# Layer 1's conditioning: partition sums folded on VectorE before TensorE finishes them

## The chip, the core and the metric

The kernel runs on one core of a Trainium2 chip. The metric is the device time of one execution in microseconds. TensorE (PE) does matrix products, with its weight loads shown apart (PEld), VectorE (DVE) and ScalarE (ACT) do elementwise work, GpSimd (POOL) a little of it, and SyncE (SP) issues most of the DMAs.

## The reference

One step of a two-layer backbone (D = 2048, 128 context tokens and 256 latent tokens, float32). Each layer is modulated by vectors that come from two conditioning vectors, one for each of the two groups of tokens:

```
mods = split(silu(cvec) @ w_ada[l] + b_ada[l], 6)        # 2048 x 12288 per layer
h = rms_norm(x, g_pre1) * (1 + sc1) + sh1
x = x + g1 * rms_norm(mixers(h @ w_in) @ w_out, g_post1)
h = rms_norm(x, g_pre2) * (1 + sc2) + sh2
x = x + g2 * rms_norm(square(relu(h @ w_mlp1)) @ w_mlp2, g_post2)
```

The change concerns only the first line, for layer 1: 12288 results for each of two vectors.

## The kernel before

Weights stream from HBM in pieces of 512 KB into four slots (`raw`). ScalarE rounds each piece to its high part `w_hi` (L544), VectorE subtracts to get the low part `w_lo` (L816, `w_low`), and TensorE takes three products for each tile: high by high, low by high, high by low. Four pieces are a quad. A semaphore (`lo_ready`) tells TensorE and the DMA queue that a piece's low part is done; SP loads the next piece into a slot when the slot's low part is done.

The MLP of layer 0 is eight chunks of eight quads, a loop over seven and then the last chunk written out with the layer's closing stage. Quads k = 0 to 3 are the up projection (`mlp_up`, products on L1345, 24 matmuls of 384 columns for one piece), quads 4 to 7 the down projection (`unit_all`, L1353, 18 matmuls of 512 columns for one piece, whose sums VectorE adds into `facc` on L1269, `add_acc`). The matmuls of the next quad may overwrite a bank only when its add is done.

Beside this, layer 1's conditioning is computed in the same loop. VectorE multiplies pieces of `w_ada` by a column of `cond` and adds them up in `ada_sums`, 128 partitions by 2 groups by 512 columns (`ada_products`, L1256 for the first and L1258 for the rest, four instructions for one piece). It does so during k = 0, 1, 2 and 4, 5, 6. Two blocks b (even, then odd) fill one set of sums, so that there are three sets in a chunk. What is left is the sum over the 128 partitions. TensorE does it in `turn_sums` (L1459): for each of 4 column tiles and 2 groups a matmul with 128 columns of `ada_sums` as weights and a column of ones, which each run as two instructions. Results land in PSUM bank `BANK_ADA`, and VectorE adds the bias (`wide_mods`, L832).

The order is written out by hand. `turn_sums` stands in TensorE's stream in quads 2, 5 and 7, after the second piece (`WIDE_TURN`, `j == 1`). The products of the odd block that it needs stand on VectorE in quads 1, 4 and 6, as the last thing of the quad (j = 3); in quads 4 and 6 the adds and another piece's products stand right ahead of them. The first products of the next even block wait on VectorE until the turn has read the old sums:

```
if begin:
    dve.wait_ge(ada_turned, ch * 3 + (ADA_BLOCKS + b // 2))
```

In layer 0's own conditioning TensorE multiplies by `cond` directly (L1429, weights of 32 columns, results in four groups of 32 PSUM partitions), and `ada_turn` (L1439) uses `sel`, which GpSimd builds at the start (L437, L440).

Of the kernel before, what the change touches and what calls it, by code (L numbers as in the profile page):

```python
# [31 lines left out]
F32 = mybir.dt.float32  # L32
F32R = mybir.dt.float32r
ALU = mybir.AluOpType
ACT = mybir.ActivationFunctionType
AX_X = mybir.AxisListType.X

P = 128
# [3 lines left out]
TOK = CTX + LAT  # L42
# [18 lines left out]
NC = 512  # L61
# [10 lines left out]
ADA_BLOCKS = 6 * D // UC  # L72
# [21 lines left out]
BANK_ACC, BANK_ADA = 4, 7  # L94
MOD = 256
# [18 lines left out]
def place(n):  # L114

    return (n + 2) % 4
# [24 lines left out]
def backbone(nc, x_prompt, x_sample, cache_k, cache_v, c, c_ctx, w_ada, b_ada, g_pre1, g_post1, g_pre2,  # L141
# [3 lines left out]
    with ctx:  # L145
        def sem(name):
            return ctx.enter_context(nc.semaphore(name))


        base = -(-nc.sbuf_base // 32) * 32  # L150
# [4 lines left out]
        def at(name, shape, dt, offset):  # L155
            return nc.alloc_sbuf_tensor_at(name, [P, *shape], dt, offset=base + offset)

        def new(name, shape, dt=F32):
            size = 4
            for n in shape:  # L160
                size *= n
            t = at(name, shape, dt, top[0])
            top[0] += -(-size // 32) * 32
            assert top[0] <= arena_bytes, (name, top[0], arena_bytes)
            return t
# [4 lines left out]
        z_at = top[0]  # L170
# [8 lines left out]
        ada_raw = new("ada_raw", [SLOTS, 4, UC])  # L179
        ident = new("ident", [P])  # L180
        ones = new("ones", [P])
        sel = new("sel", [2])
        cond = new("cond", [DT, 32])
        mods = new("mods", [DEPTH, 6 * DT, 2])
        sums_at = top[0]
        ada_sums = new("ada_sums", [2, NC])
# [7 lines left out]
        coef = new("coef", [4, DT, 2])  # L194
        sinks = new("sinks", [DEPTH, HEADS])
        nsinks = new("nsinks", [DEPTH, HEADS])
        row_max = new("row_max", [2, 2])
        nbias = new("nbias", [2, 2])
        sink_in = new("sink_in", [2, 2])
        sink_e = new("sink_e", [2, 2])  # L200
        row_sum = new("row_sum", [2, 2])
        rden = new("rden", [2, 2])


        def t_off(n):
            return t_at + 4 * n
# [25 lines left out]
        vt = at("vt", [4, 256], F32, z_at + 4 * (16 * TOK + 2048))  # L232
        facc = at("facc", [4, TT, NC], F32, z_at)
        gated = at("gated", [TT, NC], F32, z_at + 4 * 20 * TOK)
        junk = at("junk", [2, NC], F32, z_at + 4 * 16 * TOK)
        stats_at = z_at + 4 * (19 * TOK + 256)
        ss_f = at("ss_f", [TT, 4], F32, stats_at)
# [11 lines left out]
        ps = ctx.enter_context(nc.psum_tensor("ps", [P, 8, 512], F32))  # L249


        def sems(names):
            return [sem(n) for n in names.split()]
# [9 lines left out]
        xt_ready, full_act, full_dve, norm_hi, norm_lo, norm_lo_pool = sems(  # L263
            "xt_ready full_act full_dve norm_hi norm_lo norm_lo_pool")
        x0_squared, x0_var, x0_std, x0_ready = sems("x0_squared x0_var x0_std x0_ready")
        ada_used, ada_copied, ada_turned, mods_ready = sems("ada_used ada_copied ada_turned mods_ready")
        rows_landed, sinks_landed, consts_ready = sems("rows_landed sinks_landed consts_ready")
        prompt_landed, sample_landed = sems("prompt_landed sample_landed")
        rows_turned, cond_raw, cond_sig, cond_ready, x_turned, x_copied = sems(
# [15 lines left out]
        dve_chain, pool_chain = sems("dve_chain pool_chain")  # L285
# [11 lines left out]
        def wide(w, j):  # L297

            return w[:, j % 4, :, :].rearrange("p a b -> p (a b)").rearrange("p (k n) -> p k n", k=2)
# [4 lines left out]
        block = ctx.enter_context(nc.Block())  # L304
# [126 lines left out]
        def _(pool):  # L431
            chain = Chain(pool, pool_chain)
# [1 line left out]
            nc.gpsimd.memset(ones[:, :], 1.0).then_inc(consts_ready, 1)  # L434
            nc.gpsimd.memset(cond[:, :, :], 0.0).then_inc(consts_ready, 1)
            chain.link(nc.gpsimd.memset(ident[:, :], 0.0))
            chain.link(nc.gpsimd.memset(sel[:, :], 0.0))  # L437

            for i in range(4):
                chain.link(nc.gpsimd.affine_select(out=sel[:, :], in_=sel[:, :], compare_op=ALU.not_equal, fill=1.0,  # L440
                                                   base=-32 * i, pattern=[[-1, 2]], channel_multiplier=1))
            nc.gpsimd.affine_select(out=ident[:, :], in_=ident[:, :], compare_op=ALU.not_equal, fill=1.0, base=0,
                                    pattern=[[-1, P]], channel_multiplier=1).then_inc(consts_ready, 1)

# [11 lines left out]
            for layer in range(DEPTH):  # L456
# [13 lines left out]
                for i in range(2):  # L470
                    nc.gpsimd.affine_select(out=masks[:, i, :], in_=masks[:, i, :], compare_op=ALU.is_ge,
                                            fill=-1e30 / SCALE, base=0, pattern=[[2 * i - 1, P]],
                                            channel_multiplier=1 - 2 * i).then_inc(masks_ready, 1)
# [10 lines left out]
                for g, w in enumerate(POOL_WINDOWS):  # L484
                    here, there, span = pool_a[:, g, :], pool_b[:, 0:POOL_PAD], 1
                    while span < w:
                        n = POOL_PAD - 2 * span + 1
# [318 lines left out]
        def _(dve):  # L806
            chain = Chain(dve, dve_chain)
# [156 lines left out]
            for g in range(2):  # L964
                last = nc.vector.tensor_tensor(cond[:, :, g], cond_t[:, 0, DT * g:DT * g + DT], cond_t[:, 1, DT * g:DT * g + DT], ALU.mult)
# [22 lines left out]
            with dve.Fori(0, 8) as i:  # L988
# [5 lines left out]
                    out=coef[:, 0, bass.ds(i * 2, 2), :], in0=mods[:, 0, bass.ds(i * 2 + SC1, 2), :], scalar=1.0,  # L994
                    in1=pa[:, 0, bass.ds(i * 2 + G_PRE1, 2)].unsqueeze(2).to_broadcast([P, 2, 2]), op0=ALU.add, op1=ALU.mult))
                for t in range(2):
                    for g, a, b in GROUPS:
                        last = nc.vector.tensor_scalar(full[:, bass.ds(i * 2 + t, 1), a:b], full[:, bass.ds(i * 2 + t, 1), a:b],
                                                       coef[:, 0, bass.ds(i * 2 + t, 1), g], mods[:, 0, bass.ds(i * 2 + t, 1), g],
                                                       ALU.mult, ALU.add)  # L1000
# [6 lines left out]
            for layer in range(DEPTH):  # L1007
# [110 lines left out]
                for a in range(2):  # L1118
                    for b in range(2):
                        last = nc.vector.tensor_copy(kdv[64 * b:64 * b + 64, :, a, TOK:512],  # L1120
                                                     ps[64 * a:64 * a + 64, 6, 0:256].rearrange("p (t n) -> p t n", n=P))
# [119 lines left out]
                def ada_products(ch, b, j, mark0):  # L1241

                    n, k0 = ch * 6 + (ADA_BLOCKS + b), mark0 + 3 * (4 * b + j)
                    begin = b % 2 == 0 and j == 0
                    dve.wait_ge(ada_landed[j], 16 * (n + 1))
                    if begin:
                        dve.wait_ge(ada_turned, ch * 3 + (ADA_BLOCKS + b // 2))
                    for o in range(4):
                        k, g = divmod(o, 2)
                        out, src, by = ada_sums[:, g, :], wide(ada_raw, j)[:, k, :], cond[:, 8 * (b % 2) + 2 * j + k, g:g + 1]  # L1250
                        if o >= 2:
                            dve.wait_ge(dve_chain, k0 + (o - 1))
                        elif not begin:
                            dve.wait_ge(*((ada_used, 4 * n + j) if o else (dve_chain, k0)))
                        if begin and k == 0:
                            op = nc.vector.tensor_scalar(out, src, by, None, ALU.mult)  # L1256
                        else:
                            op = nc.vector.scalar_tensor_tensor(out=out, in0=src, scalar=by, in1=out, op0=ALU.mult, op1=ALU.add)  # L1258
                        op.then_inc(ada_used if o == 3 else dve_chain, 1)

                def add_acc(ch, n, t):
                    i = ch * 12 + (84 * layer + 3 * n + t)
                    if t < 2:
                        dve.wait_ge(acc_done, ch * 8 + (56 * layer + 2 * n + t + 1))
                    else:
                        dve.wait_ge(unit_used, ch * (4 * Q_CHUNK) + 4 * quad(layer, Q_MLP + 4 + n) + 4)
                    dve.wait_ge(acc_added, i + 3)
                    dst = facc[:, place(n), t, :]
                    nc.vector.tensor_tensor(dst, dst, ps[:, BANK_ACC + t, :], ALU.add).then_inc(acc_added, 1)  # L1269
# [21 lines left out]
                r, ch = 2 * layer + 1, CHUNKS - 1  # L1291
# [46 lines left out]
        def _(pe):  # L1338
# [113 lines left out]

            def turn_sums(block):

                pe.wait_ge(ada_used, block * 8 + (4 * ADA_BLOCKS + 8))
                pe.wait_ge(mods_ready, block + ADA_BLOCKS)
                for t in range(4):
                    for g in range(2):
                        last = nc.tensor.matmul(ps[:, BANK_ADA, MOD + 2 * t + g:MOD + 2 * t + g + 1], ada_sums[:, g, P * t:P * t + P],  # L1459
                                                ones[:, 0:1], start=True, stop=True)  # L1460
                last.then_inc(ada_turned, 1)

            def two_blocks(q, b, ada=None, ready=None, after=None):
# [15 lines left out]
            for m in range(4):  # L1479
                for j in range(4):  # L1480
                    ada_unit(m, j)
                if m == 0:
                    pe.wait_ge(rows_landed, 16 * 10 * DEPTH)
                    for layer in range(DEPTH):
                        for i, n in enumerate((ROWS_A, 96, 124)):
                            last = nc.tensor.transpose(ps[:, layer, P * i:P * i + n], rows[0:n, 3 * layer + i, :], ident[0:n, 0:n])
                    last.then_inc(rows_turned, 1)
                for g in range(3 * m, 3 * m + 3):
                    b, j = divmod(g, 4)
# [3 lines left out]
                    for t in range(4):  # L1493
                        last = nc.tensor.transpose(ps[:, 2 + g % 2, P * t:P * t + P], facc[:, place(j), b, P * t:P * t + P], ident[:, :])
# [7 lines left out]
            for layer in range(DEPTH):  # L1502
# [28 lines left out]
                for i in range(2):  # L1531
# [3 lines left out]
                    last = nc.tensor.transpose(ps[:, 5, 256 + P * i:256 + P * i + P], z[:, K0 + i, 0:P], ident[:, :])  # L1535
# [10 lines left out]
                for i in range(2):  # L1546
                    last = nc.tensor.transpose(ps[:, 6, P * i:P * i + P], ck[:, P * i:P * i + P], ident[:, :])
# [3 lines left out]
                for t in range(4):  # L1551
                    pe.wait_ge(pool_done, 4 * layer + t + 1)
                    for k in range(4):
                        last = nc.tensor.matmul(ps[:, t, 0:TOK], pw_w[:, k, P * t:P * t + P], act_in[:, k, :], start=k == 0, stop=k == 3)
# [142 lines left out]
                ch, r = CHUNKS - 1, 2 * layer + 1  # L1697
# [66 lines left out]
```

## Time and profile before

| | |
|---|---|
| median of 3 runs | 3445.2 us (3444.2 to 3446.15) |
| the profiled execution | 3445.5 us, of which its span is 3443.7 us |
| granted TensorE clock, mean | 0.963 |
| busy: PE, DVE, ACT, POOL | 95%, 59%, 33%, 7% |

Times in rows are microseconds from the start of the span. Matmuls overlap in the pipeline: the time from one start to the next, not the duration, is what one costs in a stream. "[0.34 <-DVE ...]" says how long the engine sat idle before the instruction and what released it. The granted clock is 1.00 at 2.4 GHz and 0.50 at 1.2 GHz.

### The profile page before, as it was taken

Reading aid. Unit: us, or ns where it says so; the run is one execution under the profiler, and the core shown is the slowest. Engines: PE = TensorE matmul, PEld = TensorE weight load, DVE = VectorE, ACT = ScalarE, POOL = GpSimd, SP = SyncE. Lnnn points to the kernel's source line nnn. Section 1 sums busy time; section 2 is a strip of 40 time slices with the busy share of each in tenths; the row PEclk is TensorE's granted clock in tenths of the full one; section 3 lists DMA queues with packets and bytes.
Section 4 is the critical chain, followed back from the end, with each engine's and each line's share of the span. In section 5 each row is a group of like instructions: output and inputs, shape, how many; then the busy total and the mean of one; then the engine's idle time right before and its main releaser. Section 6 shows DMA issues by size and latency. Waiting matters only on the chain.

```text
span 3443.7 us, 49102 instructions
## 1 busy us (share of the span) xinstructions
PE 3254.4 (95%) x17787; PEld 2834.7 (82%) x17787; DVE 2046.8 (59%) x2936; ACT 1119.5 (33%) x1567; POOL 233.3 (7%) x233
## 2 busy tenths in 40 slices
PE   5899899979999999999996998997999999999998
PEld 2587656778988989989885996676899898898997
DVE  1347665487788778887878496745333333333334
ACT  2122333342323323233234323434333332332332
POOL 0002033020000000000001031402000000000000
PEclk7799999989999999999998999998999999999999
DMA  9965477456666676656662442222444444444442
GB/s 298 292 205 186 145 244 241 141 165 215 212 213 207 192 226 212 216 192 210 219 194 82 133 125 74 68 92 80 129 127 122 131 125 128 127 123 133 128 127 93
DMA packets 430228, 566.00 MB, mean 164 GB/s; under 512 B 17689, under 2 KB 296849, under 8 KB 429745
## 3 DMA queue, kind: packets, MB, share of 16 engines
q1 hardware_dynamic: 427840, 560.02, 51.8%
q0 software_dynamic: 1344, 4.33, 0.4%
q8 instruction: 63, 1.03, 0.1%
q10 hardware_dynamic: 944, 0.32, 0.0%
q14 instruction: 37, 0.30, 0.0%
HBM read 560.93 MB, written 3.67 MB: 164 GB/s over the span
## 4 chain that ended last, share of the span: by engine, by line
PE 79%; DVE 10%; issue 4%; ACT 3%; DMA 3%; SPq 1%; DVEq 0%; ACTq 0%
PE ps L1345 37%; PE ps L1353 33%; PE ps L1429 2%; DVE conv L1029 2%; DMA ada_raw<-in_w_ada_dram 2%; DVE ada_sums L1258 2%; DVE w_lo L816 2%; PE ps L1459 1%; PE ps L1593 1%; ACT w_hi L544 1%; PE ps L1567 1%; DMA raw<-in_w_in_dram 1%; DVE h_lo L914 1%; PE ps L1581 1%; PE ps L1374 1%
## 5 line engine op out<-in xcount | busy, mean ns | idle before, releaser
L816 DVE TENSOR_TENSOR w_lo<-raw,w_hi 128x1024 fp32r<-128x1024 f32 x660 | 812.8, 1233 | 962.7 <-ACT w_hi L544 950.1
L544 ACT ACTIVATE w_hi<-raw 128x1024 fp32r<-128x1024 f32 x672 | 710.5, 1058 | 1571.2 <-PE ps L1353 812.0
L1345 PE MATMUL ps<-h_hi,w_hi 128*128 128x384 f32 x2816 | 956.5, 340 | 24.5 <-DVE h_lo L914 24.5
L1345 PE MATMUL ps<-h_lo,w_hi 128*128 128x384 f32 x2816 | 949.4, 337 | 0.0
L1345 PE MATMUL ps<-h_hi,w_lo 128*128 128x384 f32 x2816 | 949.2, 337 | 0.0
L1353 PE MATMUL ps<-w_hi,hid_hi 128*128 128x512 f32 x1536 | 603.6, 393 | 11.1 <-issue 7.7
L1353 PE MATMUL ps<-w_hi,hid_lo 128*128 128x512 f32 x1536 | 600.8, 391 | 0.0
L1353 PE MATMUL ps<-w_lo,hid_hi 128*128 128x512 f32 x1536 | 600.7, 391 | 0.0
L1345 PEld LDWEIGHTS ps<-h_hi,w_hi 128*128 128x128 f32 x2816 | 535.3, 190 | 40.6 <-issue 39.6
L1345 PEld LDWEIGHTS ps<-h_lo,w_hi 128*128 128x128 f32 x2816 | 534.9, 190 | 0.9
L1345 PEld LDWEIGHTS ps<-h_hi,w_lo 128*128 128x128 f32 x2816 | 534.8, 190 | 0.0
L1258 DVE SCALAR_TENSOR_TENSOR ada_sums<-ada_raw,cond,ada_sums 128x512 f32<-128x512 f32 x720 | 493.4, 747 | 0.0
L1353 PEld LDWEIGHTS ps<-w_hi,hid_hi 128*128 128x128 f32 x1536 | 290.2, 189 | 73.7 <-issue 8.3
L1353 PEld LDWEIGHTS ps<-w_lo,hid_hi 128*128 128x128 f32 x1536 | 290.0, 189 | 60.9
L1353 PEld LDWEIGHTS ps<-w_hi,hid_lo 128*128 128x128 f32 x1536 | 290.1, 189 | 59.2
L1429 PE MATMUL ps<-ada_raw,cond 128*32 128x256 f32 x1536 | 138.9, 460 | 39.5 <-DMA ada_raw<-in_w_ada_dram 25.5
L1353 PE MATMUL ps<-w_hi,h_hi 128*128 128x512 f32 x384 | 162.1, 422 | 0.0
L1353 PE MATMUL ps<-w_lo,h_hi 128*128 128x512 f32 x384 | 151.2, 394 | 0.0
L1353 PE MATMUL ps<-w_hi,h_lo 128*128 128x512 f32 x384 | 150.9, 393 | 0.0
L1029 DVE SCALAR_TENSOR_TENSOR conv<-glu,pc,conv 128x414 f32<-128x414 f32 x240 | 149.9, 689 | 0.0
L1269 DVE TENSOR_TENSOR facc<-facc,ps 128x512 f32<-128x512 f32 x168 | 115.1, 685 | 24.7 <-PE ps L1353 22.3
L1429 PEld LDWEIGHTS ps<-ada_raw,cond 128*32 128x32 f32 x1536 | 39.0, 120 | 107.3 <-issue 57.5
(185 smaller groups left out, 2016.3 us busy)
## 6 DMA issues: line engine op xcount, KB each, us to landing
raw<-in_w_mlp_dram SPq DMA_DIRECT2D x512, 512.0 KB, 3.9
ada_raw<-in_w_ada_dram SPq DMA_DIRECT2D x384, 512.0 KB, 4.7
raw<-in_w_in_dram SPq DMA_DIRECT2D x96, 512.0 KB, 4.5
raw<-in_w_out_dram SPq DMA_DIRECT2D x64, 512.0 KB, 4.4
out_dram<-x SPq DMA_DIRECT2D x6, 512.0 KB, 2.7
x<-in_x_sample_dram SPq DMA_DIRECT2D x1, 2048.0 KB, 10.2
pw_w<-in_w_conv_pw_dram POOLq DMA_DIRECT2D x2, 1024.0 KB, 6.0
x<-in_x_prompt_dram SPq DMA_DIRECT2D x1, 1024.0 KB, 5.0
```

Source lines behind the costliest of these rows:

```text
L544: nc.scalar.activation(w_hi[:, j % 4, :, :], raw[:, j % 4, :, :], ACT.Copy).then_inc(hi_ready, 1)
L816: nc.vector.tensor_tensor(w_lo[:, j % 4, :, :], raw[:, j % 4, :, :], w_hi[:, j % 4, :, :].bitcast(F32), ALU.subtract).then_inc(lo_ready, 1)
L914: nc.vector.tensor_tensor(h_lo[:, kts, tokens(t)], full[:, kts, tokens(t)], h_hi[:, kts, tokens(t)].bitcast(F32), ALU.subtract).then_inc(n ...
L1029: op = nc.vector.scalar_tensor_tensor(out=out, in0=src, scalar=w, in1=out, op0=ALU.mult, op1=ALU.add)
L1258: op = nc.vector.scalar_tensor_tensor(out=out, in0=src, scalar=by, in1=out, op0=ALU.mult, op1=ALU.add)
L1269: nc.vector.tensor_tensor(dst, dst, ps[:, BANK_ACC + t, :], ALU.add).then_inc(acc_added, 1)
L1345: last = nc.tensor.matmul(ps[:, 2 * pair + t, 0:TOK], w[:, j % 4, k, P * t:P * t + P], v[:, kt + k, :], start=begin and k == 0 and i == 0, ...
L1353: last = nc.tensor.matmul(ps[:, BANK_ACC + t, :], v[:, kt + k, tokens(t)], wide(w, j)[:, k, :], start=begin and k == 0 and i == 0, stop=en ...
L1374: last = nc.tensor.matmul(ps[:, 2 * (n % 2) + g, P * i:P * i + P], coef[:, k, 4 * n + i, g:g + 1].to_broadcast([P, P]), ident[:, :], start ...
L1429: last = nc.tensor.matmul(ps[32 * g:32 * g + 32, BANK_ADA, 0:UC], cond[:, 4 * j + g, :], ada_raw[:, j, g, :], start=j == 0, stop=j == 3)
L1459: last = nc.tensor.matmul(ps[:, BANK_ADA, MOD + 2 * t + g:MOD + 2 * t + g + 1], ada_sums[:, g, P * t:P * t + P], ones[:, 0:1], start=True, ...
L1567: last = nc.tensor.matmul(ps[:, e, 0:b - a], z[half, pair, P * what:P * what + P], kd[half, pair // 2, a:b], start=True, stop=True)
```

## The change

After the last products of an odd block, VectorE waits for its own sums, transposes all of `ada_sums` in squares of 32 by 32 into `flipped` (128 x 1024 in one instruction), waits for that, and adds up each run of 32 columns into `folded`, 128 x 2 x 16, which lies in unused columns of `cond`. After this a result is the sum over only four partitions, 32 apart. `turn_sums` then takes four matmuls with `fold` as weights (128 x 32, a 1 where the partition is the column modulo 32) and eight columns of `folded`, each to another 32 partitions of PSUM. It waits for `sums_folded` in place of the products' semaphore. `sel` becomes the first two columns of `fold`. Six small tiles are put into one.

```diff
-        sel = new("sel", [2])
+        fold = new("fold", [32])
+        sel = fold[:, 0:2]
         cond = new("cond", [DT, 32])
+        folded = cond[:, :, 2:4].rearrange("p n g -> p g n")
...
+        flipped = at("flipped", [2, NC], F32, z_at + 4 * 20 * TOK)
...
-            chain.link(nc.gpsimd.memset(sel[:, :], 0.0))
+            chain.link(nc.gpsimd.memset(fold[:, :], 0.0))
 
             for i in range(4):
-                chain.link(nc.gpsimd.affine_select(out=sel[:, :], in_=sel[:, :], compare_op=ALU.not_equal, fill=1.0,
-                                                   base=-32 * i, pattern=[[-1, 2]], channel_multiplier=1))
+                chain.link(nc.gpsimd.affine_select(out=fold[:, :], in_=fold[:, :], compare_op=ALU.not_equal, fill=1.0,
+                                                   base=-32 * i, pattern=[[-1, 32]], channel_multiplier=1))
...
                         op.then_inc(ada_used if o == 3 else dve_chain, 1)
+                    if b % 2 and j == 3:
+                        dve.wait_ge(ada_used, 4 * n + 4)
+                        dve.wait_ge(dve_chain, k0 + 3)
+                        nc.vector.transpose(flipped[:, :, :].rearrange("p g n -> p (g n)"),
+                                            ada_sums[:, :, :].rearrange("p g n -> p (g n)")).then_inc(sums_flipped, 1)
+                        dve.wait_ge(sums_flipped, ch * 3 + b // 2 + 1)
+                        dve.wait_ge(ada_turned, ch * 3 + b // 2 + ADA_BLOCKS)
+                        nc.vector.reduce_sum(folded[:, :, :], flipped[:, :, :].rearrange("p g (b n) -> p g b n", n=32),
+                                             AX_X).then_inc(sums_folded, 1)
...
-                pe.wait_ge(ada_used, block * 8 + (4 * ADA_BLOCKS + 8))
+                pe.wait_ge(sums_folded, block + 1)
                 pe.wait_ge(mods_ready, block + ADA_BLOCKS)
-                for t in range(4):
-                    for g in range(2):
-                        last = nc.tensor.matmul(ps[:, BANK_ADA, MOD + 2 * t + g:MOD + 2 * t + g + 1], ada_sums[:, g, P * t:P * t + P],
-                                                ones[:, 0:1], start=True, stop=True)
+                for r in range(4):
+                    last = nc.tensor.matmul(ps[32 * r:32 * r + 32, BANK_ADA, MOD:MOD + 8], fold[:, :],
+                                            folded[:, :, :].rearrange("p g (t r) -> p r t g", r=4)[:, r, :, :], start=True, stop=True)
                 last.then_inc(ada_turned, 1)
```

## Rows read from the trace of the kernel before

**Rows 1.** Busy time by stretch, one chunk of layer 0's MLP: sum over 1137.24 to 1277.54

```profile
sum 140.30, PE 139.49 PEld 127.47 DVE 111.56 ACT 43.56 POOL 0.00; mean PE 27.90 PEld 25.49 DVE 22.31 ACT 8.71 POOL 0.00
```

**Rows 2.** The chain that ended last, layer 0's MLP: start, length, what

```profile
761.89 25.07 PE ps L1345 x144
...
1040.85 26.66 PE ps L1345 x144
...
1771.26 14.12 PE ps L1353 x54
...
1787.17 12.29 PE ps L1353 x54
```

**Rows 3.** VectorE in order of time, about the first turn of a chunk

```profile
1036.05 2.73 DVE L1258 SCALAR_TENSOR_TENSOR ada_sums<-ada_raw,cond,ada_sums 128x512 f32<-128x512 f32 x4
...
1040.89 0.88 DVE L1256 TENSOR_SCALAR ada_sums<-ada_raw,cond 128x512 f32<-128x512 f32 x2 [0.97 <-PE ps L1459]
```

**Rows 4.** TensorE in order of time, the same first turn

```profile
1038.91 1.94 PE L1459 MATMUL ps<-ones,ada_sums 128*128 128x1 f32 x16 [0.34 <-DVE ada_sums L1258]
1040.71 0.42 PE L1345 MATMUL ps<-h_hi,w_hi 128*128 128x384 f32 x1
```

**Rows 5.** TensorE in order of time, second and third turn of that chunk

```profile
1091.88 1.84 PE L1459 MATMUL ps<-ones,ada_sums 128*128 128x1 f32 x16
1093.58 0.48 PE L1353 MATMUL ps<-w_hi,hid_hi 128*128 128x512 f32 x1
...
1118.81 0.50 PE L1353 MATMUL ps<-w_hi,hid_hi 128*128 128x512 f32 x1 [0.48 <-DVE facc L1269]
...
1128.82 0.48 PE L1353 MATMUL ps<-w_hi,hid_hi 128*128 128x512 f32 x1
```

**Rows 6.** VectorE in order of time, about the second and third turn

```profile
1088.39 2.74 DVE L1258 SCALAR_TENSOR_TENSOR ada_sums<-ada_raw,cond,ada_sums 128x512 f32<-128x512 f32 x4
...
1093.76 0.88 DVE L1256 TENSOR_SCALAR ada_sums<-ada_raw,cond 128x512 f32<-128x512 f32 x2 [1.50 <-PE ps L1459]
...
1100.81 2.12 DVE L1269 TENSOR_TENSOR facc<-facc,ps 128x512 f32<-128x512 f32 x3
...
1123.90 2.74 DVE L1258 SCALAR_TENSOR_TENSOR ada_sums<-ada_raw,cond,ada_sums 128x512 f32<-128x512 f32 x4
```

**Rows 7.** VectorE's groups by shape, whole span: busy, mean ns of one, idle before

```profile
L914 DVE TENSOR_TENSOR h_lo<-full,h_hi 128x512 fp32r<-128x512 f32 x24 | 35.2, 1505 | 9.2 <-ACT h_hi L604 9.2
L1140 DVE TENSOR_REDUCE row_max<-ps 128x2 f32<-128x768 f32 x32 | 30.6, 958 | 1.1
...
L894 DVE TENSOR_SCALAR facc<-x,inv_x 128x1024 f32<-128x1024 f32 x24 | 19.9, 878 | 0.4
...
L1082 DVE STREAM_SHUFFLE rot<-z 128x1024 f32<-128x1024 f32 x4 | 5.3, 1320 | 0.0
```

**Rows 8.** TensorE in order of time, layer 0's conditioning between input-projection pieces

```profile
341.14 0.64 PE L1429 MATMUL ps<-ada_raw,cond 128*32 128x256 f32 x8
341.71 0.45 PE L1345 MATMUL ps<-h_hi,w_hi 128*128 128x384 f32 x1
```

**Rows 9.** TensorE in order of time, the convolution's sums in layer 0

```profile
365.32 4.51 PE L1518 MATMUL ps<-conv,ones 128*128 128x128 f32 x16 [2.10 <-DVE row_max L1035]
```

**Rows 10.** Busy time by stretch right after it; the granted clock follows POOL's column

```profile
365.30:368.00 2.70, 2.68 (x10) 2.54 (x11) 1.44 (x2) 0.00 (x0) 0.00 (x0) 0.50 0.98 273
```

**Rows 11.** VectorE and TensorE in order of time, last turn of the last chunk

```profile
1834.47 2.74 DVE L1258 SCALAR_TENSOR_TENSOR ada_sums<-ada_raw,cond,ada_sums 128x512 f32<-128x512 f32 x4
...
1837.27 3.58 PE L1459 MATMUL ps<-ones,ada_sums 128*128 128x1 f32 x16 [3.35 <-DVE ada_sums L1258]
```

**Rows 12.** All engines in order of time, the start of the span

```profile
3.28 0.29 POOL L442 TENSOR_SCALAR_AFFINE_SELECT ident<-ident 128x128 f32<-128x128 f32 x1
...
11.13 0.23 ACT L652 ACTIVATE cond_t<-cond_t 128x32 f32<-128x32 f32 x1
```

**Rows 13.** DMA issues of the MLP's weights, from the page: KB each, us to landing

```profile
raw<-in_w_mlp_dram SPq DMA_DIRECT2D x512, 512.0 KB, 3.9
```

More of the change, by code:

```diff
@@ L196, in backbone @@
         nsinks = new("nsinks", [DEPTH, HEADS])
[L197 to L202, printed above, removed]
+        small = new("small", [6, 2, 2])
+        row_max, nbias, sink_in, sink_e, row_sum, rden = (small[:, i, :, :] for i in range(6))
         def t_off(n):
@@ L265, in backbone @@
         x0_squared, x0_var, x0_std, x0_ready = sems("x0_squared x0_var x0_std x0_ready")
-        ada_used, ada_copied, ada_turned, mods_ready = sems("ada_used ada_copied ada_turned mods_ready")
+        ada_used, ada_copied, ada_turned, mods_ready, sums_flipped, sums_folded = sems(
+            "ada_used ada_copied ada_turned mods_ready sums_flipped sums_folded")
         rows_landed, sinks_landed, consts_ready = sems("rows_landed sinks_landed consts_ready")
```

## The prediction

> **What bounds the kernel now.** I read the busy time by stretch first, then the chain that ended last, then TensorE and VectorE in order of time about each turn (the matmuls that sum over partitions). In a chunk of layer 0's MLP of 140.30 us, the only place that the change alters inside a loop, TensorE is busy for 139.49 us and VectorE for 111.56 [rows 1]. So what TensorE does or waits for there counts in full, and VectorE has slack over the chunk, but the order of the work decides where. Three turns stand in it.
>
> *First turn.* The products that it needs begin at 1036.05 and end at 1038.78 [rows 3]. TensorE has run dry at 1038.57, starts the turn at 1038.91 after 0.34 us idle, and goes on with the weights' products at 1040.71 [rows 4]. VectorE is already the last to come. What follows runs slow: 144 matmuls take 26.66 us, where the same 144 took 25.07 in the first chunk [rows 2]. The 26 us stand in six of the eight chunks. So after a pause of 2.14 us with next to no work (1038.57 to 1040.71) the clock mostly fell, for 1.59 us.
>
> *Second and third turn.* TensorE comes at 1091.88 and is through at 1093.58, 1.70 us; the products had ended at 1091.13, a margin of only 0.75 us. The third turn is through at 1128.82, so it began at 1127.12; its products ended at 1126.64, a margin of 0.48 [rows 5, 6]. Between the two, TensorE waits for VectorE's add at 1118.81, having been idle for 0.48 [rows 5]: there VectorE is the later one, too.
>
> **The change, part by part.**
>
> *VectorE, added.* The trace has no transpose in squares. The nearest row by what it does is the shuffle among 32 partitions of 128x1024, 1.32 us [rows 7]. The reduction has 1024 elements; one of 768 took 0.958 us, so 1.28 at the same rate, less a little for its fixed part: 1.25. With 0.03 for the two waits on itself, the pair costs F = 2.60 us. From below, the fastest instruction of 128x1024 elements is 0.878, which makes 1.79 for two; from above, the dearest subtraction took 1.505 for 512 [rows 7], at which rate the transpose takes 3.01, and F = 4.29. I take 2.60, since shuffle and reduction resemble the two most.
>
> *TensorE, removed and added.* A turn's 16 instructions took 1.70 us when nothing was waited for [rows 5]. The new form is there already: eight instructions with weights of 32 columns into four groups of 32 partitions, with 256 columns instead of eight, take 0.57 us from their start to the next product's [rows 8]. That is the upper end, with both switches of form in it. The lower end is nothing. I take 0.40, since 248 of 256 columns go, while loads, drain and switches stay. With nothing else changed this would be a gain of 1.30 for each of 24 turns, 31 us.
>
> *First turn after.* 1038.78 + 2.60, plus 0.13 from products to turn as in rows 3 and 4, plus 0.40 = 1041.91 against 1040.71: +1.20. The pause is now 3.34 us, so the clock should fall in all chunks: two of eight more, 0.40 on the mean. The next even block's products, which wait on VectorE for the turn (idle 0.97 before [rows 3]), come later, but the work behind them has idle time ahead of its due time.
>
> *Second turn after.* 1091.13 + 2.60 + 0.13 + 0.40 = 1094.26 against 1093.58: +0.68. The pause of 2.2 us resembles the first turn's 2.14 of before. If the clock falls, 54 matmuls of this shape lost 14.12 - 12.29 = 1.83 us [rows 2]: together +2.5. On VectorE the next low part and products are queued behind the reduction: they begin 1091.13 + 2.60 + 1.14 = 1094.87 against 1093.76, +1.1, since it wins back most of the 1.50 that it had waited [rows 6]. The third of the adds at 1100.81 follows TensorE's end of the quad, which makes VectorE 2.4 late where the clock fell. TensorE's wait at 1118.81 follows that add's successor: +2.4, or +1.1 without a fall.
>
> *Third turn after.* 1126.64 + 2.4 + 2.60 + 0.13 + 0.40 = 1132.17 against 1128.82: +3.35. The pause there is some 2.5 us; with a fall 5.2. Without either fall it is 1126.64 + 1.1 + 3.13 = 1130.87, +2.05.
>
> *A chunk.* 1.20 + 0.40 + 5.2 = 6.8 with both falls, and 1.3 less if only the third turn's comes; I count that case one time in four, as rows 2 have it for such a pause: 6.45. Seven chunks: 45.2. With no fall at the two later turns 3.65, seven chunks 25.6.
>
> *Last chunk.* The same first turn, +1.2. From the second on VectorE sets the pace: TensorE is idle for 3.35 us ahead of the last turn [rows 11]. VectorE gets two pairs, 5.2 us, and the turn, which ran at the low clock for 3.58 us, needs some 0.9: 5.2 - 2.6 = 2.6. Together 3.8.
>
> *Costed at nothing.* GpSimd builds 32 columns for 2 at the start. One selection of 128 columns takes 0.29 us; four of 32 take no longer each, and their end near 3.6 lies far ahead of ScalarE's next step at 11.13 [rows 12]. Without that cover it would be under 1 us. Low parts behind the pair come up to 2.6 us later, and so do SP's loads into their slots, which wait for them; they land in 3.9 us [rows 13] and are wanted a quad, some 16 us, later. Results for the bias come later by as much, and are read only in layer 1. The tile moved into one buffer and `fold` change no instruction's shape.
>
> *Sum.* 45.2 + 3.8 = 49.0 us on the profiled execution of 3445.5 us, which is the median of the runs, 3445.2, but for 0.3: 3494 us, +1.4%.
>
> The granted clock of 0.50 after an idle of 2.10 us [rows 9, 10] supports a fall after pauses of this length. The Trainium skill (TensorE: Matmul & The Clock Gate, A second HAM failure mode: psum-queue depth-cycling) says that short idle stretches between groups of matmuls can be enough to make the clock swing between its two levels. By that rule every late turn pays, and the sum is 7 x 6.8 + 3.8 = 51 us; by the rows 49.
>
> **The rivals.**
>
> *No fall at the later turns.* Turns two and three of before caused none, and in two of eight chunks the first did not. Against it stand the longer pauses. It gives 25.6 + 3.8 = 29.4: 3475 us.
>
> *The transpose is dearer than the shuffle.* No row prices one. If squares must be filled and then emptied, it may take two passes, 2.64 us; each further microsecond of F counts at three turns in eight chunks, 24 us, so this adds 1.32 x 24 = 32: 3526 us. The Trainium skill (VectorE: DVE Perf Modes, The three transpose paths) gives 311 ns for 128x128 in a two-byte type; eight of them, 2.49 us, would be an estimate from that page, and the sum 77 us. No run here shows it yet.
>
> *The pair is cheap enough to pay for itself.* The saved 1.30 us of each turn win where the pair ends early. The three turns change by F - 1.40, F - 1.49 and F - 1.65 with no fall: the sign turns at F = 1.5 us, 0.75 for each instruction, below the fastest 1024-element row of 0.878 [rows 7]. At F = 1.0 the first turn's pause would shrink too and its fall go: (0.40 + 1.2 + 1.14) x 8 = 22 us less, 3423. At 1.8 with no falls it is still some 10 us slower.
>
> **How the numbers follow.** Forecast 0.66; no fall 0.16; dearer transpose 0.12; cheap pair 0.04, half of it within 0.2%; something not seen here 0.02. A difference of 0.2%, 7 us, is about what a measurement of this kernel can tell. Slower 0.95, no change 0.03, faster 0.02. The forecast's own range is 3480 to 3510: 0.2 us of the turn either way is 5 us, a tenth of F 2.4, and a fall may cost more or less. For 8 in 10 it reaches down into the no-fall case with a slightly cheaper pair, 3468, and up to the dearer transpose, 3526.
>
> **What the profile after would show.** The transpose near 1.3 us and the reduction near 1.25, 24 of each; the turn as eight instructions, with TensorE idle ahead of it for about 2.9, 1.8 and 2.1 us, released by the reduction; the clock at 0.50 behind the turns, three times a chunk; the chunk's period at 146 to 147 us instead of 140.3, layer 1 as before. The prediction is wrong if the pair takes well under 2 us, if the clock holds at the later turns, or if TensorE waits elsewhere, for a low part that came late.

## The result, and the profile after

The changed kernel takes 3483.8 us (median of 4 runs, 3483.4 to 3487.8) against 3444.7 us of the kernel before in the same session (3440.4 to 3446.2): the ratio is 1.0117, 95% interval 1.0102 to 1.0132. It is slower by 39 us; the forecast was 49. The profiled execution's span is 3481.6 us, 37.9 more than before, at a mean granted clock of 0.958 instead of 0.963.

VectorE's groups by shape show the two new instructions of the changed kernel, beside the shuffle from which the transpose was priced:

```profile
L1262 DVE STREAM_TRANSPOSE flipped<-ada_sums 128x1024 f32<-128x1024 f32 x24 | 29.9, 1245 | 2.7
L1266 DVE TENSOR_REDUCE cond<-flipped 128x32 f32<-128x1024 f32 x24 | 29.3, 1222 | 0.8
...
L1081 DVE STREAM_SHUFFLE rot<-z 128x1024 f32<-128x1024 f32 x4 | 5.3, 1321 | 0.0
```

The transpose is 1.245 us and the reduction 1.222. With the waits around them the pair takes 2.6 us, as the next view has it: VectorE in order of time about the first turn of the fourth chunk. The products end at 1195.78, the reduction at 1198.41.

```profile
1193.05 2.73 DVE L1257 SCALAR_TENSOR_TENSOR ada_sums<-ada_raw,cond,ada_sums 128x512 f32<-128x512 f32 x4
1195.91 1.25 DVE L1262 STREAM_TRANSPOSE flipped<-ada_sums 128x1024 f32<-128x1024 f32 x1
1197.19 1.22 DVE L1266 TENSOR_REDUCE cond<-flipped 128x32 f32<-128x1024 f32 x1
1198.32 1.21 DVE L815 TENSOR_TENSOR w_lo<-raw,w_hi 128x1024 fp32r<-128x1024 f32 x1
1199.45 0.88 DVE L1255 TENSOR_SCALAR ada_sums<-ada_raw,cond 128x512 f32<-128x512 f32 x2
```

TensorE in order of time at the three turns of that chunk:

```profile
1198.54 0.30 PE L1466 MATMUL ps<-cond,fold 128*32 128x8 f32 x8 [2.96 <-DVE cond L1266]
1198.77 0.69 PE L1353 MATMUL ps<-h_hi,w_hi 128*128 128x384 f32 x1
...
1251.80 0.25 PE L1466 MATMUL ps<-cond,fold 128*32 128x8 f32 x8 [1.85 <-DVE cond L1266]
1251.98 0.50 PE L1361 MATMUL ps<-w_hi,hid_hi 128*128 128x512 f32 x1
...
1278.74 0.50 PE L1361 MATMUL ps<-w_hi,hid_hi 128*128 128x512 f32 x1 [0.36 <-DVE facc L1277]
...
1289.33 0.25 PE L1466 MATMUL ps<-cond,fold 128*32 128x8 f32 x8 [2.09 <-DVE cond L1266]
1289.51 0.50 PE L1361 MATMUL ps<-w_hi,hid_hi 128*128 128x512 f32 x1
```

At each turn TensorE now stands idle, for 2.96, 1.85 and 2.09 us, and what releases it is the reduction. Before, it was 0.34 us at the first turn and nothing at the others [rows 4, 5]. The turn itself shrank from 1.70 us to 0.18 (at the first from 1.80 to 0.23): the saving is real, and smaller than the wait ahead of it.

The clock, by stretches: two behind the second and the third turn of that chunk, and below them two whole chunks. The granted clock is the first number behind POOL's column.

```profile
1253.40:1256.20 2.80, 2.80 (x8) 2.23 (x7) 2.80 (x5) 0.00 (x0) 0.00 (x0) 0.50 0.62 187
1290.90:1293.40 2.50, 2.50 (x7) 1.92 (x6) 0.56 (x1) 0.00 (x0) 0.00 (x0) 0.50 0.62 184
```

```profile
1299.58:1444.23 144.65, 137.03 (x697) 123.47 (x697) 118.67 (x153) 43.56 (x44) 0.00 (x0) 0.98 0.63 203
1153.95:1299.58 145.63, 138.37 (x697) 124.61 (x697) 118.75 (x153) 43.56 (x44) 0.00 (x0) 0.96 0.63 202
```

A chunk took 140.30 us before, with TensorE busy for 139.49 of them [rows 1]. Now it takes 144.65 or 145.63, and TensorE is busy for 137 or 138: it has less to do and waits more. The two lengths alternate. In the chain that ended last they differ at the second turn: 36 matmuls behind it take 10.02 us in one chunk, where the clock fell, and 24 of them 5.68 in the next (5.58 before), where it held.

```profile
1252.05 10.02 PE ps L1361 x36
...
1289.58 10.01 PE ps L1361 x36
...
1344.42 26.73 PE ps L1353 x144
...
1397.77 5.68 PE ps L1361 x24
...
1434.35 9.88 PE ps L1361 x36
```

So behind the second turn the clock fell in three of seven chunks, behind the third (9.8 to 10.0 for 36 matmuls, 8.29 before) in all seven, and behind the first (26.5 to 27.8 for 144) in all eight.

So the loss has two parts. Over the seven chunks of the loop TensorE waits 48.5 us ahead of the turns, where it waited about 3 before, while the turns themselves take some 32 us less. The slow stretches behind them make up some 20 of the 37.5 us that the seven chunks lose. This is an estimate from the chain that ended last: behind the first turn 187.8 us for the seven runs of 144 matmuls against 183.4, behind the third 69.6 for the seven runs of 36 against 58.0, and about 1.5 for each of the three falls behind the second.

### The profile page after: what moved, and what is told of

Read it like the earlier page. It is cut to its first block, busy times and chain, and to the rows that moved or that the text cites. A ratio compares the mean times of both kernels' runs of the same rounds, so it can differ in the third digit from the quotient of the medians.

```text
span 3481.6 us, 48856 instructions
## 1 busy us (share of the span) xinstructions
PE 3235.3 (93%) x17595; PEld 2804.9 (81%) x17595; DVE 2104.3 (60%) x2984; ACT 1119.7 (32%) x1567; POOL 233.3 (7%) x233
## 4 chain that ended last, share of the span: by engine, by line
PE 74%; DVE 14%; issue 6%; ACT 4%; DMA 3%; ACTq 0%; DVEq 0%; SPq 0%
PE ps L1353 37%; PE ps L1361 29%; DVE ada_sums L1257 3%; DVE conv L1028 2%; PE ps L1437 2%; DVE w_lo L815 2%; DMA ada_raw<-in_w_ada_dram 2%; PE ps L1600 1%; ACT w_hi L543 1%; PE ps L1574 1%; DVE flipped L1262 1%; DVE h_lo L913 1%; DVE cond L1266 1%; PE ps L1588 1%; DMA raw<-in_w_in_dram 1%
## 5 line engine op out<-in xcount | busy, mean ns | idle before, releaser
L1361 PE MATMUL ps<-w_hi,hid_hi 128*128 128x512 f32 x1536 | 611.4, 398 | 11.8 <-issue 7.7
```

Source lines behind the costliest of these rows:

```text
L1361: last = nc.tensor.matmul(ps[:, BANK_ACC + t, :], v[:, kt + k, tokens(t)], wide(w, j)[:, k, :], start=begin and k == 0 and i == 0, stop=en ...
```

## The experiments

Each is compared with the kernel before, run beside it on the same chip. Beside the medians of this table the changed kernel's is 3483.8.

| run | median us | ratio to before | 95% interval |
|---|---|---|---|
| small matmuls alone | 3399.4 | 0.9877 | 0.9861 to 0.9894 |
| pair alone | 3445.6 | 1.0002 | 0.9992 to 1.0012 |
| turn one piece later, no wait for it | 3418.6 | 0.9926 | 0.9909 to 0.9943 |
| transpose done twice | 3525.6 | 1.0242 | 1.0225 to 1.0259 |
| turn one piece later, wait kept | 3438.6 | 0.9984 | 0.9974 to 0.9994 |
| wait taken away alone | 3481.2 | 1.0104 | 1.0087 to 1.0121 |
| turn two pieces later, no wait | 3423.4 | 0.9938 | 0.9922 to 0.9955 |
| old turn one piece later | 3470.4 | 1.0076 | 1.0060 to 1.0093 |
| later turn, adds first in quad 6 | 3422.0 | 0.9938 | 0.9922 to 0.9955 |
| later turn, adds first in quads 5 and 6 | 3403.6 | 0.9875 | 0.9859 to 0.9892 |

The theory is one of order: the pair is on the path because the turn stands right behind it. Its rivals are load (2.5 us more on VectorE cost what they cost, wherever the turn stands) and form (the small matmuls cost TensorE something).

**The small matmuls alone.** VectorE's lines of the change are taken out, so the small matmuls add up columns of zeros; what the run leaves out is layer 1's conditioning.

```diff
-                    if b % 2 and j == 3:
...
-                        nc.vector.transpose(flipped[:, :, :].rearrange("p g n -> p (g n)"),
...
-                        nc.vector.reduce_sum(folded[:, :, :], flipped[:, :, :].rearrange("p g (b n) -> p g b n", n=32),
...
-                pe.wait_ge(sums_folded, block + 1)
+                pe.wait_ge(ada_used, block * 8 + (4 * ADA_BLOCKS + 8))
```

> The four small matmuls alone: VectorE does neither transpose nor reduction, and the turn waits for the products as before the change (it reads columns of zeros, so layer 1's conditioning is left out of the result). Theory of order (the new pair of VectorE instructions stands ahead of the turn, and TensorE waits for it): the small turn takes 0.2 us for 1.70, the first turn's pause falls from 2.14 to 0.6 and the clock holds, so 3 x 1.5 + 1.2 = 5.7 us less in each of eight chunks, about 3400. Rival of the form (32-column weights between 128-column ones cost TensorE switches and its clock): no gain, 3440 or more.

3399.4 us, as the theory of order has it. By itself the form costs nothing: it wins 44 us, and the clock holds at all turns. In the chain that ended last, 144 matmuls behind the first turn take 25.18 us in this run, and 36 behind the third 8.39:

```profile
1162.11 25.18 PE ps L1344 x144
...
1211.99 5.68 PE ps L1352 x24
1237.11 8.50 PE ps L1352 x36
1245.78 8.39 PE ps L1352 x36
```

**The pair alone.** `turn_sums` is as before the change; the transpose and the reduction stay.

```diff
-                pe.wait_ge(sums_folded, block + 1)
+                pe.wait_ge(ada_used, block * 8 + (4 * ADA_BLOCKS + 8))
...
-                for r in range(4):
...
+                for t in range(4):
+                    for g in range(2):
+                        last = nc.tensor.matmul(ps[:, BANK_ADA, MOD + 2 * t + g:MOD + 2 * t + g + 1], ada_sums[:, g, P * t:P * t + P],
+                                                ones[:, 0:1], start=True, stop=True)
```

> The pair alone: VectorE transposes and adds up as in the change, but the turn is the old one, eight large matmuls on the sums, which waits for the products only; nothing reads the folded sums. Theory of order: the turns come on time, VectorE is 1.1 us late after the second turn, which shows at the third: about 1 us a chunk, 3453. Rival of the load (2.5 us more on VectorE at three places cost what they cost, wherever TensorE waits): 3480 or more.

3445.6 us, the time of before. The load theory, by which the 59 us of VectorE's work (29.9 + 29.3) would have made it 3480 or more, falls. The expected 1 us a chunk is there all the same: a chunk in which the clock held behind the first turn takes 139.77 us (1003.39 to 1143.16), where the kernel before took 138.76 for one (1277.54 to 1416.30). The starts of two successive chunks in the chain that ended last, in the kernel before, then in this run:

```profile
1277.54 33.32 PE ps L1345 x192
...
1416.30 33.32 PE ps L1345 x192
```

```profile
1003.39 33.32 PE ps L1353 x192
...
1143.16 33.32 PE ps L1353 x192
```

TensorE's waits for VectorE's adds grew, from 3.4 us in seven chunks to 8.2 (waits of TensorE by releaser, 720 to 1740 us, in the same order):

```profile
PE ps L1353 <- DVE facc L1269: 3.4, 7, 0.5
```

```profile
PE ps L1361 <- DVE facc L1277: 8.2, 14, 0.6
```

What offsets this is the clock, which fell behind the first turn in two of eight chunks only (26.66 and 26.59 for 144 matmuls; 25.07 to 25.10 in the other six), where it had fallen in six: four times 1.59 us less. Why it fell less often behind the same pause is not shown.

**The turn one piece later.** TensorE comes to the turn a piece later, and VectorE's wait for the turn ahead of the next even block goes, since the transpose has taken the sums away by then.

```diff
-                    if begin:
-                        dve.wait_ge(ada_turned, ch * 3 + (ADA_BLOCKS + b // 2))
...
-                        if first and k in WIDE_TURN and j == 1:
+                        if first and k in WIDE_TURN and j == 2:
```

> The change with the turn one piece later in TensorE's stream (after the third piece of its quad), and without VectorE's wait for the turn ahead of the next even block, which reads nothing that the turn still needs. Theory of order: the pair is hidden behind a piece of 4.1 us, the pauses and the low clock at the turns go, and 1.5 us a turn is won, less what VectorE's later add at the start of quad 7 takes back: 1.6 to 3.4 us less a chunk than before the change, 3418 to 3432. Rival of the load: it stays within 10 us of the changed kernel, 3474 or more.

3418.6 us: within the expected range, faster than before, and 65 us below the changed kernel, with the same work on both engines. TensorE in order of time at the second turn and at the start of quads 6 and 7: no idle time ahead of the turn, and the wait that is left is for the adds, at quad 6 (1.97 us) and quad 7 (0.64).

```profile
1087.20 0.25 PE L1464 MATMUL ps<-cond,fold 128*32 128x8 f32 x8
1087.38 0.50 PE L1359 MATMUL ps<-w_hi,hid_hi 128*128 128x512 f32 x1
1093.73 0.50 PE L1359 MATMUL ps<-w_hi,hid_hi 128*128 128x512 f32 x1 [1.97 <-DVE facc L1275]
...
1110.99 0.50 PE L1359 MATMUL ps<-w_hi,hid_hi 128*128 128x512 f32 x1 [0.64 <-DVE facc L1275]
```

**The transpose twice.**

```diff
-                        dve.wait_ge(sums_flipped, ch * 3 + b // 2 + 1)
+                        dve.wait_ge(sums_flipped, ch * 6 + b // 2 * 2 + 1)
+                        nc.vector.transpose(flipped[:, :, :].rearrange("p g n -> p (g n)"),
+                                            ada_sums[:, :, :].rearrange("p g n -> p (g n)")).then_inc(sums_flipped, 1)
+                        dve.wait_ge(sums_flipped, ch * 6 + b // 2 * 2 + 2)
```

> The change with the transpose done twice, one after the other. Theory of order: 1.28 us more ahead of each of 24 turns, all of it on the path, some 31 us above the changed kernel: 3515. Rival (VectorE has slack at one or two of the three turns): 10 to 20 us, 3495 to 3505.

3525.6 us, 42 above the changed kernel, where the 1.28 us at 24 turns make 31. TensorE's waits ahead of the turns (720 to 1740 us) are 3.60 us each, where in the changed kernel 48.5 us in 21 turns make 2.31:

```profile
PE ps L1469 <- DVE cond L1269: 72.0, 20, 4.3
```

So there is no slack at the turns of the loop. Most of the rest goes with the clock: behind the second turn it now fell in all seven chunks of the loop (10.00 to 10.04 us for 36 matmuls), and behind the first 144 matmuls take 27.3 to 27.6 us, where in the changed kernel it was 26.5 to 26.8 in seven of eight chunks.

**The wait kept, with the later turn.** The diff is the one of the turn one piece later without its first two lines.

> The turn one piece later as in the run before (3418.6), but with VectorE's wait for the turn kept ahead of the next even block. Theory of order: TensorE now comes to the second turn some 4.1 us later, VectorE stands before the next products for about 1.4 us, and the add that TensorE waits for at quad 7 is as much later: 8 x 1.4 = 11 us above that run, 3429. Rival (the wait alone holds the gain): back at 3445 or more.

3438.6 us, between the two. Its cost was put at 11 us and is 20: the place is right (VectorE stands 1.48 us before the next products), but TensorE's wait for the adds is at quad 6, not at quad 7, and behind it the clock fell in all seven chunks. TensorE in order of time: idle for 3.55 us, then a start every 0.43 us instead of 0.23.

```profile
1107.07 0.79 PE L1361 MATMUL ps<-w_hi,hid_hi 128*128 128x512 f32 x1 [3.55 <-DVE facc L1277]
1107.66 0.63 PE L1361 MATMUL ps<-w_hi,hid_lo 128*128 128x512 f32 x1
1108.09 0.63 PE L1361 MATMUL ps<-w_lo,hid_hi 128*128 128x512 f32 x1
```

**The wait taken away alone.** Those first two lines without the rest.

> The change with that wait taken away and the turn where the change has it. Theory of order: VectorE has no idle time before the next even block in the changed kernel's rows, so the wait costs nothing there: 3484, within 5 us. Rival (the wait is what makes VectorE late for the adds): 10 to 20 us less.

3481.2 us, the changed kernel's time within its scatter. With the turn in its old place the wait costs nothing; with the later turn it costs 20 us. Of the 65 us between the changed kernel and the turn one piece later, 45 come with the place alone, and 20 with the wait that the new place makes worth dropping.

**The turn two pieces later.** As the turn one piece later, with `j == 3`.

> Without that wait and with the turn two pieces later, after the fourth piece of its quad. Theory of order: once the pair is hidden, a later turn gains nothing more: 3418, within 5 us. Rival (one piece still left a pause at some turn): 5 to 10 us less.

3423.4 us, 5 above one piece and not below it; the intervals overlap (0.9922 to 0.9955 against 0.9909 to 0.9943). One piece had hidden the pair.

**The old turn one piece later.** This is the kernel before, with only the place altered.

```diff
-                        if first and k in WIDE_TURN and j == 1:
+                        if first and k in WIDE_TURN and j == 2:
```

> The kernel before the change with nothing altered but the place of its turn, one piece later in TensorE's stream. Theory of order: the old turn reads the sums themselves, so VectorE's next products wait some 4 us longer at the second turn and the add at quad 7 comes as much later, against a first turn without its pause: about 2.5 us more a chunk, 3465. Rival (the gain of the later turn, 25 us, has nothing to do with the pair): 3415 to 3425.

3470.4 us. Moving alone loses 26 us: VectorE's next products wait for the later turn, 5.58 us at the second where it was 1.50, and TensorE then stands idle for 3.62 us ahead of quad 6, where before it did not wait. So the later turn wins nothing by itself. Its gain needs the pair, which makes the turn small and frees the sums for VectorE.

**The adds ahead of products.** Both runs start from the turn one piece later without the wait. In quad 6, then also in quad 5, the second piece's products go behind the adds; the second of the two runs has the third turn behind the fourth piece as well. The diff is the second run's, beyond the later turn; the first has `k == 6` in place of `k > 4`.

```diff
+                    behind = (1, 2) if k > 4 else (2,)
...
-                                ada_products(ch, ADA_OF_QUAD[k + 1], 2, mark0)
+                                for i in behind:
+                                    ada_products(ch, ADA_OF_QUAD[k + 1], i, mark0)
...
-                        if products and not (late and j == 2):
+                        if products and not (late and j in behind):
...
+                        if first and k in WIDE_TURN and j == (3 if k == 7 else 2):
```

> The version with the later turn and without VectorE's wait for it (3418.6), and in quad 6 VectorE does the second piece's products behind the adds instead of ahead of them. Theory of order: the adds come 2.7 us earlier, TensorE's wait of 2.0 us at the start of quad 7 goes in seven chunks, 14 us less: 3404. Rival (what is left there is not that wait, or the third turn now comes too early): 3415 to 3420.

3422.0 us, a miss by 18 us. I had taken the 1.97 us for quad 7's; it is quad 6's, as the rows of the later turn show, and quad 7's is 0.64. Quad 7's wait went, quad 6's stayed.

> As the run before, with the adds ahead of the second piece's products in quad 5 as well as in quad 6, and the third turn behind the fourth piece of quad 7. The trace of the run before shows TensorE's wait for an add, 1.97 us, at the start of quad 6 and none at quad 7, and 0.42 at the third turn. Theory of order: these waits go, 2 to 2.4 us a chunk in seven chunks: 15 us less than 3418 to 3422, some 3404. Rival (VectorE has too much to do in quads 5 and 6, so the wait moves on to the next place): 3415 or more.

3403.6 us, 40 below the kernel before, and 80 below the changed one with the same instructions on VectorE and TensorE. Waits of TensorE for the adds, 720 to 1740 us: 2.6 us for seven chunks, where the changed kernel waited 48.5 for the reduction (the changed kernel, then this run):

```profile
PE ps L1466 <- DVE cond L1266: 48.5, 21, 3.0
```

```profile
PE ps L1361 <- DVE facc L1275: 2.6, 7, 0.4
```

## Why the prediction was right, and where its sizes were off

*The mechanism* was right: VectorE's pair stands ahead of each turn, TensorE waits for it, and the saving of the small matmuls is less than the wait. The small matmuls alone and the pair alone are both no slower than before; only together, in this order, do they cost 39 us.

*The pair.* F was put at 2.60 us and measures 2.63. The transpose was 0.08 below the shuffle, the reduction 0.03 below its estimate, and the two waits, ahead of the transpose and of the reduction, 0.16 together where 0.03 was put. The rival of a dear transpose is out: the trace has 1.245 us, where two passes were 2.64. The estimate from the Trainium skill (VectorE: DVE Perf Modes, The three transpose paths), eight times its figure for 128x128 in a two-byte type, was 2.49 us; the measurement is half of that. The cheap pair is out as well.

*The turn* was mis-sized: 0.40 us, against 0.18 to 0.23. Of the known price of 0.57 with 256 columns, I had struck off less than half for the columns that go. This made each turn some 0.2 us too dear, 0.6 a chunk.

*The clock.* A fall was counted in all chunks at the first and third turn, which is what came, and three times in four at the second, where it was three in seven. The two kinds of chunk differ by 145.63 - 144.65 = 0.98 us, which makes 0.3 a chunk too much. A fall behind the third turn cost 1.5 to 1.7 us (9.8 to 10.0 against 8.29) where 1.83 was put, 0.2 more. The Trainium skill (TensorE: Matmul & The Clock Gate, A second HAM failure mode: psum-queue depth-cycling) has it that short idle stretches between groups of matmuls can be enough to make the clock swing. The third turn agrees with that (idle for 2.09 us, seven of seven), the second only in part (1.85 us, three of seven).

*A chunk* grew by 37.5 / 7 = 5.4 us on the mean, forecast 6.45; the last one starts its long run of products at 1734.37 instead of 1696.91. The 0.6, 0.3 and 0.2 above add up to that difference, but they are no full account of it: against them, the falls behind the first turn came to 0.63 a chunk (187.8 against 183.4 us in seven) where 0.40 was put, 0.2 the other way, and what offsets that is not shown.

*The last chunk* is the step that failed: 3.8 us were put, and 0.9 came. Its first closing add starts at 1884.59 instead of 1846.21, 38.4 later, and 37.5 of these were there at its start. (Layer 1 behind it took 0.5 less, which leaves 37.9; why is not shown.) The prediction had VectorE set the pace from the second turn on, with nothing to win back. But before the change its adds at the end of quad 5 waited for TensorE twice, 0.67 us each. Behind the pair at the second turn VectorE is 40.8 us late (1839.15 for 1798.37), and behind these adds only 39.0 (1850.92 for 1811.88): that takes back 1.7 of the pair's 2.5. VectorE in order of time, before and after:

```profile
1808.55 0.69 DVE L855 TENSOR_TENSOR facc<-ps,facc 128x512 f32<-128x512 f32 x1
1809.92 0.69 DVE L855 TENSOR_TENSOR facc<-ps,facc 128x512 f32<-128x512 f32 x1 [0.67 <-PE ps L1353]
1811.28 0.69 DVE L855 TENSOR_TENSOR facc<-ps,facc 128x512 f32<-128x512 f32 x1 [0.67 <-PE ps L1353]
1811.88 0.74 DVE L1258 SCALAR_TENSOR_TENSOR ada_sums<-ada_raw,cond,ada_sums 128x512 f32<-128x512 f32 x1
```

```profile
1849.12 1.88 DVE L854 TENSOR_TENSOR facc<-ps,facc 128x512 f32<-128x512 f32 x3
1850.92 1.41 DVE L1257 SCALAR_TENSOR_TENSOR ada_sums<-ada_raw,cond,ada_sums 128x512 f32<-128x512 f32 x2
```

And the last turn, which had run for 3.58 us at the low clock [rows 11], took 0.30 instead of the 0.9 that was put, although TensorE had been idle for 5.92 us:

```profile
1878.83 0.30 PE L1466 MATMUL ps<-cond,fold 128*32 128x8 f32 x8 [5.92 <-DVE cond L1266]
```

*Costed at nothing*: GpSimd's start, the loads behind later low parts and the bias were rightly put at nothing: the MLP's first run of products starts at 715.03 instead of 715.58, and over the seven chunks TensorE's waits are for the reduction and, as before, some 3.5 us for adds, none for a low part.

So the forecast was too high in two places, by 7.7 us in the seven chunks and by 2.9 in the last, and its range from 3480 to 3510 still held the sum. What stays open is why the clock falls behind one second turn and not behind the next, with the same idle time of 1.85 us ahead of both; no run separates that from the length of the chunk.

## What to carry to other kernels

Work that moves from the engine that bounds to one with slack still costs its latency, less the margin that was there, where the consumer stands right behind it in program order. Look at the margin between producer and consumer (here 0.75 and 0.48 us, and none at the first turn), not at the busy shares: of the pair's 2.63 us, 1.85, 2.09 and 2.62 came as new waiting. Move the consumer with it, and look for waits that the move made needless: with the turn one piece later, the adds ahead of products and the old wait dropped, the same instructions take 3403.6 us instead of 3483.8. A pause of TensorE can be paid a second time by the clock: here this was about half of the loss.

## What the runs showed of the hardware that was not expected

- Eight instructions with weights of 32 columns and eight moving columns, into four groups of 32 partitions, take 0.18 us from their start to the next product's, between products with 128-column weights; with 256 moving columns it was 0.57 [rows 8].
- The transpose of 128x1024 float32 in squares of 32 took 1.245 us, less than the shuffle of the same size, 1.321.
- Equal pauses don't always lower the clock. In the kernel before, the first turn's pause of 2.14 us was followed by the low clock in six of eight chunks, with the pair alone and the same pause in two of eight. In the changed kernel what follows the second turn's pause of 1.85 us alternates from chunk to chunk. Behind the third turn's pause the clock fell in seven of seven chunks there (2.09 to 2.13 us), and in five of seven with the wait taken away alone (2.10 to 2.13).
